# Encoder layer on eight cores: order of transposes, norm and residuals between the out-projection and the up-projection

### What does this kernel compute?

```python
def mixer_block(h, ...):
    z = rms_norm(h, norm_g) @ w_in                    # D_MODEL = 1024
    q, k, v, u, g = jnp.split(z, SPLITS, axis=-1)
    ...
    a = window_attention(q, k, v, sink) @ w_attn_out
    f = fourier_mix(u) @ w_fourier
    gates = jax.nn.sigmoid((g + b_gate).astype(jnp.float32)).astype(h.dtype)
    merged = gates[..., :D_MODEL] * a + gates[..., D_MODEL:] * f
    return merged @ w_out

def sq_relu_mlp(h, norm_g, w_up, w_down):
    t = rms_norm(h, norm_g) @ w_up                    # D_FF = 4096
    return jnp.square(jax.nn.relu(t)) @ w_down

# trunk: h = h + mixer_block(h); h = h + sq_relu_mlp(h); h = rms_norm(h, norm_final_g)
```

### Which lines change?

The out-projection of tile 0 takes both column halves chunk by chunk, instead of one half after the other. The transposes of tiles 0 and 1 stand between the halves of tiles 2 and 3 instead of behind them. The transposes of tiles 2 and 3 move into the early up-projection of tiles 0 and 1, behind its second and fourth chunk. VectorE puts the norm of the tile before, and the copy of the tile before that, between the two residual halves of a tile, with the copy ahead of the norm. ScalarE gets one small Sqrt before it waits for the last merge (its result is overwritten), and copies the transposed tiles 0 and 1 one tile earlier.

```diff
@@ up_early(st, t0, t1), TensorE @@
                         if t1 == 4:
                             ins.then_inc(b.full, 1)
+                        if t0 == 0 and f % 2 == 1:
+                            transposed(st, 2 + f // 2)
@@ out-projection, TensorE @@
-                    for t in range(4):
+                    ob = [take(e, RO, ("o", st, 0, hf)) for hf in range(2)]
+                    for c in range(8):
+                        e.wait_ge(S_merge.sem, S_merge.after(st * 8 + c))
+                        for hf in range(2):
+                            ins = e.matmul(ob[hf].tile[:, :], lhsT=mT[:, c, 0:128],
+                                           rhs=Wout[:, c, hf * 512:(hf + 1) * 512], start=(c == 0), stop=(c == 7))
+                            if c == 7:
+                                ins.then_inc(ob[hf].full, 1)
+                    for t in range(1, 4):
                         for hf in range(2):
                             b = take(e, RO, ("o", st, t, hf))
                             for c in range(8):
-                                if t == 0 and hf == 0:
-                                    e.wait_ge(S_merge.sem, S_merge.after(st * 8 + c))
                                 ins = e.matmul(b.tile[:, :], lhsT=mT[:, c, t * 128:(t + 1) * 128],
                                                rhs=Wout[:, c, hf * 512:(hf + 1) * 512], start=(c == 0), stop=(c == 7))
                             ins.then_inc(b.full, 1)
-                        if t >= 2:
-                            transposed(st, t - 2)
+                            if t >= 2 and hf == 0:
+                                transposed(st, t - 2)
                     up_early(st, 0, 2)
-                    transposed(st, 2)
                     up_early(st, 2, 3)
-                    transposed(st, 3)
                     up_early(st, 3, 4)
@@ ScalarE @@
+                    e.activation(out=stat(0, 0, 1), in_=bg[:, 0:1], func=AF.Sqrt, scale=0.0, bias=1.0)
                     e.wait_ge(S_merge.sem, S_merge.after(st * 8 + 7))
                     for t in range(4):
                         freed(e, ("o", st, t, 1))
                         square_sqrt(st, 0, t)
-                        if t >= 2:
-                            to_xnT(st, t - 2)
+                        if 1 <= t <= 2:
+                            to_xnT(st, t - 1)
                     to_xnT(st, 2)
                     to_xnT(st, 3)
@@ VectorE @@
                     for t in range(4):
                         e.wait_ge(S_xh[t].sem, S_xh[t].after(st))
-                        for hf in range(2):
-                            residual(("o", st, t, hf), t, hf)
+                        residual(("o", st, t, 0), t, 0)
+                        if t >= 2:
+                            to_xnT(st, t - 2)
                         if t >= 1:
                             norm2(st, t - 1)
-                        if t >= 2:
-                            to_xnT(st, t - 2)
+                        residual(("o", st, t, 1), t, 1)
                     norm2(st, 3)
                     to_xnT(st, 2)
                     to_xnT(st, 3)
```

### Where does the old version spend its time?

The page is one execution under the profiler, slowest core; times in us unless marked ns, Lnnn a source line. Parts: engine busy times, 40 slices in busy tenths (PEclk is TensorE's granted clock), DMA queues, the critical chain, the costliest instruction groups (busy, mean ns, idle before and its releaser), DMA issues.

```text
span 3111.5 us, 49448 instructions; the slowest of 8 cores (3086.3 to 3111.5 us)
## 1 busy us (share of the span) xinstructions
PE 2743.5 (88%) x16357; PEld 1360.6 (44%) x16357; DVE 1345.4 (43%) x1906; ACT 1070.7 (34%) x2097; POOL 600.6 (19%) x700
## 2 busy tenths in 40 slices
PE   5777767764889999898999999999899999999998
PEld 3444445442334444444444444444444444444443
DVE  3656544433443452534525335262353624446242
ACT  4656544332331332413324233241323413234131
POOL 2443223522410121101212012120111201112000
PEclk9999888975899999999999999999999999999999
DMA  7776889786963334233342333424343342433423
GB/s 200 217 221 181 262 233 218 173 195 184 158 154 129 124 122 166 75 122 128 130 161 79 133 119 131 147 89 147 104 136 135 102 155 96 136 122 113 158 76 121
DMA packets 162914, 455.14 MB, mean 146 GB/s; under 512 B 34965, under 2 KB 55725, under 8 KB 161907
## 3 DMA queue, kind: packets, MB, share of 16 engines
q1 hardware_dynamic: 142303, 381.14, 38.5%
q0 software_dynamic: 17200, 59.13, 9.5%
q10 hardware_dynamic: 3168, 11.72, 1.0%
HBM read 400.03 MB, written 96.72 MB: 160 GB/s over the span
## 4 chain that ended last, share of the span: by engine, by line
PE 67%; SPq 2%; issue 2%; DVE 1%; POOL 1%; ACT 1%; DMA 0%; another core or an unknown queue 0%; POOLq 0%; DVEq 0%; ACTq 0%
PE ps L1367 21%; PE ps L1353 19%; PE ps L1309 10%; PE ps L1334 4%; PE ps L1294 3%; PE ps L1323 2%; PE ps L1318 2%; PE ps L1267 2%; SPq L1398 2%; PE ps L1240 1%; PE ps L1260 1%; DVE sb L1548 1%; PE ps L1276 0%; ACT L1484 0%; POOL sb L1626 0%
## 5 line engine op out<-in xcount | busy, mean ns | idle before, releaser
L1367 PE MATMUL ps<-sb,sb 128*128 128x512 bf16 x3072 | 666.9, 379 | 0.4
L1353 PE MATMUL ps<-sb,sb 128*128 128x512 bf16 x2688 | 620.1, 386 | 6.1 <-DMA sb<-wup_bf 6.1
L1367 PEld LDWEIGHTS ps<-sb,sb 128*128 128x128 bf16 x3072 | 299.7, 98 | 365.6 <-issue 5.9
L1555 DVE TENSOR_TENSOR sb<-ps,sb 128x512 f32<-128x512 f32 x192 | 132.4, 690 | 643.8 <-PE ps L1367 567.1
L1353 PEld LDWEIGHTS ps<-sb,sb 128*128 128x128 bf16 x2688 | 265.1, 99 | 331.8 <-issue 28.6
L1606 DVE TENSOR_TENSOR sb<-sb 128x512 bf16<-128x512 f32 x384 | 258.3, 701 | 290.9 <-ACT sb L1525 288.0
L1525 ACT ACTIVATE sb<-ps 128x512 f32<-128x512 f32 x384 | 225.4, 598 | 425.7 <-PE ps L1353 408.7
L1626 POOL TENSOR_TENSOR sb<-sb,sb 128x512 bf16<-128x512 bf16 x184 | 210.2, 1162 | 747.1 <-ACT sb L1475 747.1
L1309 PE MATMUL ps<-sb,sb 128*128 128x512 bf16 x1536 | 348.1, 380 | 0.0
L1652 POOL TENSOR_TENSOR mT<-sb,sb 128x512 bf16<-128x512 f32 x96 | 121.2, 1263 | 1104.4 <-DVE sb L1589 1104.4
L1463 ACT ACTIVATE xn<-sb 128x1024 bf16<-128x1024 f32 x48 | 50.1, 1044 | 636.0 <-DVE sb L1555 636.0
(11 more groups left out here) (124 smaller groups left out, 2704.3 us busy)
## 6 DMA issues: line engine op xcount, KB each, us to landing
sb<-wup_bf SPq DMA_DIRECT2D x192, 512.0 KB, 3.3
sb<-wdn_bf SPq DMA_DIRECT2D x192, 512.0 KB, 3.3
sb<-xsr SPq DMA_DIRECT2D x81, 512.0 KB, 4.9
sb<-xp SPq DMA_DIRECT2D x64, 512.0 KB, 8.1
yp<-sb SPq DMA_DIRECT2D x32, 512.0 KB, 3.5
xnT_scr<-sb SPq DMA_DIRECT2D x48, 256.0 KB, 7.6
sb<-xnT_scr SPq DMA_DIRECT2D x12, 1024.0 KB, 13.3
us<-u_s SPq DMA_DIRECT2D x19, 432.0 KB
```

Of the source, the lines that this page charges most:

```text
L1353: ins = e.matmul(b.tile[:, :], lhsT=wups[j % 3][:, kt, (f % 2) * 128:(f % 2 + 1) * 128], rhs=xnT[st % 2][:, :, kt, :], start=(kt == 0), st ...
L1367: ins = e.matmul(b.tile[:, :], lhsT=actT[:, i * 4 + f, t * 128:(t + 1) * 128], rhs=wdns[j % 4][:, f, :], start=(i == 0 and f == 0), stop=( ...
L1555: e.tensor_tensor(out=x_, in0=b.tile[:, :], in1=x_, op=ALU.add).then_inc(b.free, 1)
```

### What were the times without the change?

| what | value |
|---|---|
| timed runs | 3109.7 and 3456.36 us (median 3283.03) |
| profiled execution | 3113.04 us |
| its span (slowest core, core 5) | 3111.5 us |
| spans of the cores | 3086.3 to 3111.5 us |
| TensorE busy | 2743.5 us, 88% |
| VectorE busy | 1345.4 us, 43% |
| ScalarE busy | 1070.7 us, 34% |
| GpSimd busy | 600.6 us, 19% |
| chain that ended last, TensorE's share | 67% |
| granted TensorE clock, mean by core | 0.949 to 0.955 |

### Did it help?

New time over old: 0.9759, so faster.

The changed kernel took 0.9759 of the time before, with a 95% interval from 0.9748 to 0.9771: against 3110.1 us that is 3035 us, 75 us less (71 to 78).

What follows compares the result with a forecast made beforehand. The prediction took TensorE to bound the third stage, waiting 67.7 us at the handover from out-projection to up-projection. From 3112 us it took 56 us for waits and 11 us for the clock: 3045 us, range 3024 to 3076.

Steps and rivals of the forecast that it cites:

- The waits of 67.7 us shrink to about 12.: At the handover from out-projection to up-projection, TensorE's waits of 67.7 us fall to 1 us a stage, 12 in all.
- a wait of 0.8 us for the norm of tile 3 in each stage: At the handover, TensorE still waits some 0.8 us a stage ahead of tile 3's transpose, for its norm.
- a chain of 4.8 us from the end of the out-projection: Tile 3's residual, square and read, root and reciprocal, scale and handovers take 4.8 us, against about 4.1 us of TensorE work.
- The 0.2 us behind it: At the handover, a further 0.2 us a stage left behind the 0.8 us wait for the norm of tile 3.
- The term of 56 us: What the handover's waits give back over 12 stages: 67.7 - 12 = 56 us.
- The merge wait goes by interleaving the halves of tile 0.: In tile 0's out-projection, 14 matmuls instead of 7 precede the last merge; its 0.8 us wait goes, about 10 us in all.
- The clock gives back 11 us.: In the early up-projection, losses to a clock that fell at the long wait, 1 us a stage at most, go: 11 us.
- The sum, 3045 us.: Whole kernel: 3112 - 56 - 11 = 3045 us, 2.2% faster.
- the base of 3112 us: The whole kernel's time before the change, from which the forecast subtracts its terms.
- The table load leaves the norm chain of tile 0.: At the handover, the root's table load of 1.28 us no longer stands in tile 0's norm chain.
- The copies ahead of the early up-projection, and the transposes inside it.: Early up-projection: its 2.84 us wait for copies nearly goes; two 0.94 us waits around tiles 2 and 3 mostly go.
- The way to the other side: VectorE's copy ahead of the norm delays norms and transposes; TensorE waits 1 us more in each stage: 3124 us.

### Why was the prediction right, and where a step missed?

The main cause, shown: TensorE's waits between out-projection and up-projection fell from 67.7 to 9.1 us over 12 stages, and the up-projection behind them, whose clock had fallen behind the longest of these waits in some stages, became shorter: its early part alone was busy for 14.9 us less. That makes 73.5 us on the slowest cores, where the kernel gained 75 us (ratio 0.9759, interval 0.9748 to 0.9771).

That the two numbers agree so well is in part luck, because the slowest core before had lost most in just this piece. On the other seven the early up-projection gave back about 9 us, and the rest of the up-projection another 9: in the mean of the eight cores the whole up-projection was busy for 724.1 us before and 706.4 us after, 17.7 us less, and the out-projection for 2.0 us more. With the waits that is 74.3 us, and the third stage became 73.2 us shorter.

- **The waits of 67.7 us shrink to about 12.** Right, with 9.1 us left. The forecast of what would be left, a wait of 0.8 us for the norm of tile 3 in each stage, is what the trace shows: 12 waits, of at most 0.8 us. It was reached in part by luck. The forecast took the norm of tile 3 as a chain of 4.8 us from the end of the out-projection, with links of 3.6 us and the remaining 1.2 us put down to handovers. In the trace some 0.7 us of these were no handover: the out-projection ended at 2724.78, and the last residual half started at 2725.48 because VectorE was still scaling tile 2. The 0.2 us behind it did not appear, since the copy of tile 2 runs beside the transpose of tile 3. The term of 56 us measured 58.6.
- **The merge wait goes by interleaving the halves of tile 0.** Right: 10.1 us became none, and with the halves put back alone, the kernel was 13 us slower and waited 10.1 us for the merge again.
- **The clock gives back 11 us.** The mechanism was right, the size too low: 17.7 us less busy time in the up-projection, in the mean of the eight cores. Two steps were off. The forecast allowed 1 us a stage at most, while the stage that it read had lost 1.39 us (8.94 against 7.55 us). And it counted the early up-projection alone, which was busy for 97.9 to 105.5 us by core before against 90.6 us at a granted clock of 1.00: 7 to 15 us. The rest of the up-projection gave back 8.4 us more, which the forecast did not have. There the clock fell behind the wait for the attention's exponential, in 9 to 12 of 12 stages before and in 6 or 7 after, though the wait kept its length. Why it fell less often is open: it did so in 6 to 8 stages with only the transposes of tiles 0 and 1 and the order around them put back, and in 5 to 7 with only these moved.
- **The sum, 3045 us.** It was 10 us too high. The waits were worth 2.6 us more than forecast and the clock 6.7 us more; the out-projection took 2.0 us more, and the base of 3112 us was the span of one execution, where the median time was 3110.1 us. That leaves about 1 us.
- **The table load leaves the norm chain of tile 0.** This step missed what the load was worth and why. The prediction put it beside the waits as a help of its own. Alone on the kernel before, the early load changed nothing (ratio 0.9995, 0.9984 to 1.0006), for there VectorE takes both residual halves of tile 1 ahead of the norm of tile 0, which starts 3.53 us behind its square with the load in the chain and without it. Taken out of the changed kernel it cost 18 us (11 to 24; TensorE's waits grew by 13.2). What was missed is that the new order on VectorE ties the tiles together: norm of a tile, then second residual half of the next, then its square, root and norm, at 3.8 us a turn. A delay in the first tile then reaches the fourth undiminished, and the first turn stretched by just the 1.28 us of the load, from 3.80 to 5.08 us.
- **The copies ahead of the early up-projection, and the transposes inside it.** Right for both. With the first two transposes and the order around them put back, a wait of 2.9 us a stage returned and 13.8 us of busy time with it, 36 us in all. Whether TensorE's, VectorE's or ScalarE's part of that order did it was not told apart. With the last two transposes put back behind their pieces, two waits of up to 1.3 us a stage returned, 20 us in all.
- **The way to the other side**, that VectorE's copy ahead of the norm delays each norm and then each transpose, is half there: the loop is real, but TensorE's first three transposes of a stage start 3.90 and 4.08 us apart, more than a turn of 3.8 us. Only ahead of the last does TensorE have less work than a turn, and only that one is waited for.

The four parts cost 13, 18, 36 and 20 us when undone one at a time, 87 us in sum. As three of them are good to about 7 us only, and the 36 us rest on two executions, that is not clear of the 75 us of the whole; by the length of the third stage they cost 9, 15, 36 and 17 us, 77 in sum against 73. So undone from the changed kernel they nearly add up. Put in alone they need not: the load is worth nothing without the new order, while the first two transposes with their order were worth 33 us alone (25 to 41).

The clock is told by rows as well: with the first two transposes and their order put back, 16 matmuls of 256 columns right behind a wait of 2.87 us took 3.38 us (0.21 us each) and the next 16 took 1.91 us (0.12 each, with the end of the last one in it), the first at the low level (granted 0.53 from 2754.3 to 2757.5) and the second at the high one (1.00 from 2758.2 to 2760.2). The Trainium skill, page "TensorE: Matmul & The Clock Gate", Part 1, says that the array runs at 1.2 GHz after it has been idle and at 2.4 GHz once it has been busy. By those rows the trace agrees: slow behind the break, full speed again 16 matmuls later, and about twice the time at the low level.

### What carries over to other kernels?

When a tile's work goes around several engines, put independent matmuls between each hand-off and its return, and check that each engine's program order sets pieces in the order in which others need them. Then draw the order as a loop: an instruction that stands between two others of the next tile can close a cycle, and once its turn is near the bottleneck engine's pace, what is in it is paid (of a table load of 1.28 us, 1.1 us a stage), where it was free before. A break of the bottleneck engine can cost more than its length, since the clock may fall behind it; so remove the longest break first.

### What did the runs show of the hardware that was not expected?

- Among the breaks ahead of the early pieces that come in every stage, only the long one had a fallen clock behind it. (It also fell behind the 2.15 us wait for the attention's exponential in the kernel before: granted 0.50 from 2812.4 to 2815.4 us, 1.00 from 2818.6 to 2822.0. The change leaves that wait, and the clock stayed up behind it in more stages: in the changed kernel it was granted 1.00 from 2554.5 to 2557.5, behind one such wait, and 0.50 from 2738.45 to 2741.45, behind another.) In two kernels (the changed one with its last two transposes put back, and the one before with only the first two transposes and their order moved) the breaks ahead of the early pieces were at most 1.3 us each, 24 of them with 26.4 and 26.5 us in sum, and there the first piece was busy for 43.8 us on all eight cores. In the three kernels with a wait of 2.84 to 2.9 us in each stage (the one before, the same with the early table load, and the changed one with the old order put back) it was 50.9 to 62.5 us, by core: the same wait was followed by a low clock in some stages and not in others (32 matmuls took 5.04 us in a stage of the kernel before, and 3.65 us in one of that with the early load, both behind 2.84 us).
- A table load of ScalarE cost its 1.28 us and no more: the root started 0.01 us behind its end (2724.41 + 1.28 = 2725.69, root at 2725.70), and the loop's first turn grew by 1.28 us. The Trainium skill, page "ScalarE: Activation LUTs", section "What ACT_TABLE_LOAD costs", gives about 1283 ns for the load, with which the trace agrees, and a drain of about 1380 ns besides, about 2.66 us for a switch. No such drain stands in this loop: the load began 0.07 us after the accumulator's read ended, and the turn went from 3.80 to 5.08 us, where an estimate by the page's 2.66 us would be 6.46. For this kernel the measurement holds.
